# ScalarE sums one of the four key pages of each decode chunk, VectorE the other three

**Trace summary.** How to read it: one execution, slowest core, us unless ns; L and a number is a source line. 1 busy time by engine, 2 the same in 40 slices (tenths; PEclk the granted TensorE clock), 3 DMA queues, 4 the chain that set the end, 5 groups by cost and what they waited for, 6 DMA issues and landing times. The chain is left out here.

```text
span 2210.0 us, 20800 instructions
## 1 busy us (share of the span) xinstructions
PE 1672.3 (76%) x7665; PEld 867.1 (39%) x7665; DVE 1343.5 (61%) x1909; ACT 408.2 (18%) x1049; POOL 710.8 (32%) x564
## 2 busy tenths in 40 slices
PE   4699868898999555667667345888896199999990
PEld 2343334333333104666666333445553133333330
DVE  3999889888889736777775373466764311111117
ACT  1200000000000022234333102233431011111111
POOL 1236556545466435233333000000000233434413
PEclk9799966999999756999999656899997599999995
DMA  8578999999999992123210237010100699999857
GB/s 298 210 286 339 422 419 414 420 419 422 419 422 423 417 415 83 62 74 124 72 67 14 57 141 240 24 48 24 48 24 20 241 353 409 391 422 395 329 179 270
DMA packets 121898, 544.59 MB, mean 246 GB/s; under 512 B 27791, under 2 KB 34383, under 8 KB 77870
## 3 DMA queue, kind: packets, MB, share of 16 engines
q0 software_dynamic: 63824, 416.06, 46.5%
q1 hardware_dynamic: 57718, 127.14, 16.1%
q10 hardware_dynamic: 256, 0.07, 0.0%
HBM read 575.93 MB, written 52.15 MB: 284 GB/s over the span
## 5 line engine op out<-in xcount | busy, mean ns | idle before, releaser
L551 PE MATMUL ps<-ram 128*128 128x512 f32 (+1 forms) x1152 | 488.7, 578 | 0.0
L466 DVE TENSOR_TENSOR ram<-ram 128x2048 f32<-128x2048 f32 x128 | 293.1, 2290 | 72.3 <-DMA ram<-in_cache_k,pd_pages 69.3
L551 PEld LDWEIGHTS ps<-ram 128*128 128x128 f32 x1152 | 221.3, 209 | 283.0 <-issue 283.0
L473 DVE TENSOR_REDUCE ram<-ram 128x32 f32<-128x2048 f32 x128 | 291.5, 2278 | 0.0
L328 POOL DMA_INDIRECT ram<-in_cache_k,pd_pages x128 | 168.1, 1313 | 298.3 <-DVE ram L473 276.1
L563 PE MATMUL ps<-ram 128*32 128x512 f32 x1024 | 170.0, 757 | 113.1 <-DMA ram<-in_cache_v,pd_pages 101.5
L335 POOL DMA_INDIRECT ram<-in_cache_v,pd_pages x128 | 209.5, 1637 | 118.7 <-PE ps L563 62.6
L1593 POOL DMA_DIRECT2D scr_hn<-am_hn x9 | 6.1, 676 | 483.6 <-DVE am_hn L1724 483.6
L2197 PE MATMUL ps<-arena,ex_xT 128*64 128x512 f32 x704 | 156.2, 597 | 0.0
L388 ACT ACTIVATE ram<-ps 128x512 f32<-128x512 f32 (+1 forms) x72 | 39.2, 545 | 547.3 <-PE ps L551 547.3
L2169 DVE COPY ex_hhT<-ps 128x256 f32<-128x256 f32 x32 | 13.6, 424 | 204.0 <-PE ps L2212 204.0
(11 more groups left out here) (387 smaller groups left out, 2525.3 us busy)
## 6 DMA issues: line engine op xcount, KB each, us to landing
ram<-scr_proj SPq DMA_DIRECT2D x36, 768.0 KB, 7.6
scr_ys<-ex_y SPq DMA_DIRECT2D x64, 256.0 KB, 7.0
scr_proj<-ram SPq DMA_DIRECT2D x63, 256.0 KB, 7.2
ram<-in_w_in SPq DMA_DIRECT2D x7, 2048.0 KB, 30.1
ram<-in_x SPq DMA_DIRECT2D x9, 512.0 KB, 4.5
x<-scr_proj SPq DMA_DIRECT2D x1, 4608.0 KB, 14.9
am_x<-in_x SPq DMA_DIRECT2D x9, 512.0 KB, 3.6
scr_hn<-am_hn POOLq DMA_DIRECT2D x9, 512.0 KB, 3.2
```

The source lines that it names most:

```text
L466: v.tensor_tensor(keys[:, j % RING], keys[:, j % RING], bc(q[:, b:b + 1, :], P, CHUNK, HW), ALU.mult).then_inc(k_mult, 1)
L473: v.tensor_reduce(s[:, b % 2, CHUNK * i:CHUNK * (i + 1), :], keys[:, j % RING].rearrange("p a (c j) -> p a c j", j=DQ), AX_X, ALU.add).the ...
L551: last = pe.matmul(ps[:, 4 + u % 4, 0:wd], xT[:, t, c * P:(c + 1) * P], w_in[:, n % NW, c, 0:wd], start=(c == 0), stop=(c == KD - 1))
```

**Timings so far.**

- time, median of 3 runs: 2213.08 us (2212.48 to 2214.78)
- span of the profiled execution: 2210.0 us (its own time apart from the span is not given)
- busy: TensorE, VectorE, ScalarE, GpSimd: 1672.3, 1343.5, 408.2, 710.8 us
- moved by DMA: 544.59 MB, mean 246 GB/s

**Task.**

```python
def diff_attn_sample(q, k_new, v_new, k_past, v_past, lam):
    scale = DA_DQK ** -0.5                      # DA_DQK = 64
    s_past = jnp.einsum('bqhcd,bkhcd->bhcqk', q, k_past) * scale   # b=8, h=4, c=2, d=64, k=8192
    s_new = jnp.einsum('bqhcd,bkhcd->bhcqk', q, k_new) * scale
    ...
    p = jax.nn.softmax(jnp.concatenate([s_past, s_new], axis=-1), axis=-1)
    w = p[:, :, 0] - lam * p[:, :, 1]
    return (jnp.einsum('bhqk,bkhv->bqhv', w[..., :p_len], v_past)
            + jnp.einsum('bhqk,bkhv->bqhv', w[..., p_len:], v_new))
```

**Change tried.** The products of the last of the four pages of a chunk are summed on ScalarE, in eight activations of 128x64 that write each group's sum with `accum_out`; VectorE's reduction covers three pages. A key buffer is free when both have finished (`k_used` and `k_summed`), and the maximum of a sample waits for both. In ScalarE's queue the sums of chunks 0 to 3 stand among the first squares and copies, those of chunk j from 4 on ahead of the unit copies of step j.

```diff
@@ decode_pool
             if j >= RING:
                 pool.wait_ge(k_used, j - RING + 1)
+                pool.wait_ge(k_summed, j - RING + 1)
@@ decode_act
+        def sum_last_page(j):
+            b, i = j // CHUNKS, j % CHUNKS
+            act.wait_ge(k_mult, j + 1)
+            if i == 0 and b >= 2:
+                act.wait_ge(e_ready, b - 1)
+            for c in range(C):
+                part = keys[:, j % RING, DVE_PAGES, c * DQ:(c + 1) * DQ]
+                last = act.activation(part, part, ACT.Copy, accum_out=s[:, b % 2, CHUNK * i + DVE_PAGES, c:c + 1])
+            last.then_inc(k_summed, 1)
...
             copy_xT(k - 2)
             if k < 7:
                 copy_out(k - 3)
+            sum_last_page(k - 5)
         copy_xT(TILES - 2)
         copy_xT(TILES - 1)
         u = FIRST_UNITS
         for j in range(STEPS + V_LAG):
+            if TILES - 5 <= j < STEPS:
+                sum_last_page(j)
             for u in units_of(j):
                 copy_out(u)
@@ decode_dve, score
-            v.tensor_reduce(s[:, b % 2, CHUNK * i:CHUNK * (i + 1), :], keys[:, j % RING].rearrange("p a (c j) -> p a c j", j=DQ), AX_X, ALU.add).then_inc(k_used, 1)
+            v.tensor_reduce(s[:, b % 2, CHUNK * i:CHUNK * i + DVE_PAGES, :], keys[:, j % RING, 0:DVE_PAGES].rearrange("p a (c j) -> p a c j", j=DQ), AX_X, ALU.add).then_inc(k_used, 1)
@@ decode_dve, maximum
             dve.wait_ge(k_used, CHUNKS * (b + 1))
+            dve.wait_ge(k_summed, CHUNKS * (b + 1))
@@ gdn_sp
         sp.wait_ge(decode.k_used, STEPS)
+        sp.wait_ge(decode.k_summed, STEPS)
```

More of the change, by code:

```diff
@@ L167 @@
     k_used: object
+    k_summed: object
     w_ready: object
@@ L232, in project_and_decode @@
     k_loaded, v_loaded = [kept(f"k_loaded{i}") for i in range(RING)], [kept(f"v_loaded{i}") for i in range(RING)]
-    pages_ready, k_mult, k_used, v_used = sem("pages_ready"), sem("k_mult"), sem("k_used"), sem("v_used")
+    pages_ready, k_mult, k_used, k_summed, v_used = sem("pages_ready"), sem("k_mult"), sem("k_used"), sem("k_summed"), sem("v_used")
     kn_used, dsteps = sem("kn_used"), sem("dsteps")
@@ L236, in project_and_decode @@
     w_ready, pv_done, o_copied, o_stored = sem("w_ready"), sem("pv_done"), sem("o_copied"), sem("o_stored")
-    N_PRE = 6 + CHUNK + 4
+    DVE_PAGES = CHUNK - 1
     row0 = CONV_W - 1 + LP
@@ L584, in decode_pe @@
                 weigh(j - V_LAG)
-    done = Decoded(mm_done, evac, k_used, w_ready, kn_used, zeroed, pv_done, o_copied, o_stored, sample_out)
+    done = Decoded(mm_done, evac, k_used, k_summed, w_ready, kn_used, zeroed, pv_done, o_copied, o_stored, sample_out)
     return done, decode_sp, decode_pool, decode_act, decode_dve, decode_pe
```

**After the run.** New time over old: 1.0058, so slower.

| | before | after |
|---|---|---|
| time, median of 4 runs | 2212.78 us (2212.08 to 2214.78) | 2224.10 us (2218.84 to 2231.76) |
| ratio, 95% interval | | 1.0058 (1.0037 to 1.0080) |
| span of the profiled execution | 2210.0 us | 2230.0 us |
| busy VectorE, ScalarE | 1343.5, 408.2 us | 1276.4, 659.1 us |
| first weighing of values starts | 181.1 us | 188.3 us |

The kernel became slower by 0.6%. The profiled execution is the slowest of the four, 7.7 us above their median: of its 20 us, 7.2 arise before the first weighing, 4.9 between the first and the last, and 7.9 behind the changed stage, in code that is the same. Over the eight profiles of this study that last part moved from 1369.9 to 1381.3 us, and in a second trace of this same kernel it took 1373.4 us, as in the kernel before; so the 7.9 us can't be put down to the change by this trace.

The account below looks back on a forecast made before the run. Transfers were taken to bound the stage from about 200 to 820 us; before, VectorE was 95% and TensorE 100% busy. Terms -12 + 10 + 1, about -1 us, gave 2212 us, range 2206 to 2221.

Parts of the forecast that it names:

- VectorE saves 570 ns a step: In the first stage, a quarter off each VectorE reduction of 2278 ns: 570 ns, 55 us over 96 steps.
- While the transfers are full this only lengthens its waits for keys: From about 200 to 820 us key bytes stay the same, so VectorE's saving only lengthens its waits: worth 0.
- An activation of 64 columns with its accumulator takes 0.3 us, 2.5 us a page: ScalarE's added sums: 0.3 us per overlapped activation, 2.5 us a page, well under a step.
- The forecast's way to a slower kernel: Activations of 0.5 us, 4 us a page; ScalarE can't catch up, values start 8 us late: 2221 us; slower: chance 0.26.
- Chunk 8's keys come some 12 us later: At the start, chunk 4's sum stands behind a unit copy at 110.86 us, delaying chunk 8's keys some 12 us.
- Most of that delay is made up by step 22: In the first steps, sums follow the units at 3.8 us a step, making up most of chunk 8's 12 us delay.
- that the start could come earlier by some microseconds: Before 200 us, the first weighing could gain about 2 us, perhaps 2 more if earlier norms start the units sooner.
- The sum of the start, -12 + 10 + 1: Before the first weighing: VectorE's gain, the part TensorE's units take back, and the remaining delay; about -1 us in all.
- 12 us gained by VectorE: Before 200 us, some 21 steps with VectorE 95% busy could give 21 x 0.57 = 12 us.
- 10 of them lost to TensorE: TensorE, 100% busy before 200 us, must finish the first 22 steps' units before values are weighed: +10 us.
- 1 us left of the delay: At the first weighing, what remains of the 12 us delay of chunk 8's keys: +1 us.
- Between the first and the last weighing the change is worth 0: From about 200 to 820 us transfers bound the stage, so the change was to be worth 0 there.

**Why the prediction was wrong.**

The forecast was 2212 us, no change; the kernel took 2224.1 us against 2212.8, a ratio of 1.0058 (1.0037 to 1.0080), and on another chip 2226.3 against 2210.4. The main cause is the order of ScalarE's queue in the first steps: the sum of chunk 4 stands behind the copies of two projection units that TensorE finishes only at 100.6 and 107.5 us, the key buffer is not free till then, GpSimd holds chunk 8's load back for 22 us, and VectorE has a gap of 13.8 us. With the unit copies of the first 23 steps moved up to five steps later in that queue, nothing else changed and every sum still on ScalarE, the kernel took 2208.1 us on that other chip, a ratio of 0.999 (0.997 to 1.001). A smaller part of the loss arises after the start, from what the change adds to ScalarE's queue.

Point by point:

- *VectorE saves 570 ns a step.* Right: the reduction went from 2278 to 1745 ns, 533 ns.
- *While the transfers are full this only lengthens its waits for keys.* Right: 51 us saved between 220 and 750 us, 53.7 us more waited. And with VectorE summing three pages from chunk 26 on, the fourth left out and nothing on ScalarE, the time was that of before (ratio 1.0009, 0.9993 to 1.0024).
- *An activation of 64 columns with its accumulator takes 0.3 us, 2.5 us a page.* A little too high: one follows the other every 0.24 us, 1.95 us a page. The forecast's way to a slower kernel, activations of 0.5 us that start the values 8 us late, 2221 us, came out near the measured time by luck: the values did start 7.2 us late, but not for that reason.
- *Chunk 8's keys come some 12 us later.* Right: its load started at 110.76 instead of 97.86 us, 12.9 us later, and its multiplication at 115.99 instead of 106.30 us, 9.7 us later.
- *Most of that delay is made up by step 22.* This is the step that failed first. The prediction counted only the pace of ScalarE's sums, 3.8 us a step. But a sum can't start before its chunk has been multiplied, and that chunk's load can't start before the sum four chunks earlier: after the gap the chain of load, product and sum goes round the ring of four buffers. GpSimd's load of chunk 10 waited another 4.02 us for ScalarE, whose sum stood behind a third unit copy, and VectorE waited another 11.5 us for keys up to 220 us (25.3 in all, 4.5 in the kernel before). Chunk 8's load took 5.2 us from its start at 110.76 us to the product at 115.99. The Trainium skill ("DMA: Bandwidth & Descriptors", section "Anatomy of one DMA — SWDGE (gpsimd) path") gives 2.0 us and the bytes over 436 GB/s for such a load, by estimate 4.4 us for this 1.05 MB; the trace's 5.2 us, which take in GpSimd's instruction of 0.94 us, are 0.8 us above that. Chunk 22 was still 7.8 us late (182.84 against 175.07 us), and the first values were weighed at 188.3 instead of 181.1 us in one trace, at 184.7 in another. With the copies moved later it was 175.4 us: that the start could come earlier by some microseconds was right, in a kernel whose queue lets it.
- *The sum of the start, -12 + 10 + 1: 12 us gained by VectorE, 10 of them lost to TensorE, 1 us left of the delay.* It came out at +3.6 and +7.2 us in the two traces. The mis-sized term is the last: against the 175.4 us with the copies moved, the delay left at the first weighing was 9.3 and 13.0 us, not 1.
- *Between the first and the last weighing the change is worth 0.* The second step that failed. It took 660.2 and 660.3 us instead of 655.5. With the sums on ScalarE only from chunk 26 on, so with the start as before, the kernel was still slower by 0.25% (0.11 to 0.40). The cause lies in what is added to ScalarE's queue: eight activations a chunk on other data, for which no other engine waited, cost as much with VectorE's work unchanged, 0.22% (0.06 to 0.38). The prediction asked of ScalarE only whether 2.5 us fit into a step.

The late part builds up gradually. The start of the last key product of the stage, against before at 751.31 us, was 749.51 us with the three-page sums alone and 757.49 us with the activations that nobody needs; at chunk 61 the same two stood at 382.95 and 384.61 us against 384.22. So the 6 us arise after about 385 us, where the transfers fall below full in places (377 GB/s between 450 and 470 us, where the kernel before has 420). That the added activations hold up ScalarE's other work doesn't show: between 385 and 750 us ScalarE still waited for TensorE before 35 of its 36 unit copies (all 36 before) and for VectorE before all four exponentials, as before. Between 450 and 470 us GpSimd held a value load back for 5.22 us until TensorE had weighed the values in that buffer, but the kernel before did so for 4.74 us with transfers nearly full. How the added activations lower the transfers, the traces don't name; it stays open.

Even with the copies moved, the kernel doesn't gain what its start gains: chunk 49 was multiplied 10.3 us earlier than before, the last chunk 4.4 us earlier, so over half of the lead in the keys is lost. Of the lead in the weighings, 5.7 us at the first, 4.3 us are left at the end of the last.

The Trainium skill ("Perfetto Trace Analysis", section "Optimizing Scalar/DVE Operations") says that offloading some work to ScalarE may make sense where VectorE is saturated. Here VectorE was saturated only up to about 200 us, with 52.5 of 55 us busy from 110 to 165 us; and even there the gain hung on where the offloaded work stood in ScalarE's queue.

**What to carry to other kernels.**

Before work is moved to an engine, look at what that engine waits for in program order, not only at its busy time: ScalarE was busy a tenth of the time, but it stood waiting for TensorE in between, and whatever is queued behind such a wait inherits it. When the moved work releases a buffer, set its start by the timeline of both engines and put it ahead of the waits that come later; here the order of one queue was worth 18 us, and the moved work in the better order gained 2.3 us, which its interval doesn't tell from nothing. The delay in this ring of buffers wasn't made up at the pace of the sums alone; the whole round of load, use and release set how fast it shrank, from 9.7 us at chunk 8 to 7.8 at chunk 22.

**What the runs showed of the hardware.**

Eight activations of 128x64 with an accumulator follow each other every 0.24 us, with each accumulator's read of 0.19 us overlapped, so ScalarE spends 1.95 us on a page that costs VectorE 0.53 us. In the 20 us from 180 us on, around the end of TensorE's wait of 12.2 us, its granted clock was 0.66 in the mean, where the kernel before had 1.00, and the weighing behind the wait took 1.94 us instead of 1.07, so the late start cost TensorE some speed as well. Activations on ScalarE that no other engine waits for (2 us in each step of about 5.5 us), with their waits for VectorE's products, came with a stretch bound by transfers that was 6.9 us longer in 655; why is open.
